# Third time chunk of a folded convolution in four row groups, the conformer half moved inside that stage, and expert rows gathered by token lists

## The chip, the cores and the metric

The kernel runs on one core of a Trainium2 chip, in one launch, all in fp32. The metric is the device time of the execution in microseconds (us); lower is better. A run's time is a little longer than the profile's span, which counts from the first to the last instruction.

## What is computed

A two-layer model on 528 tokens (16 meta tokens, 512 of input) of width 1024. Layer 0 mixes by latent attention and neighbourhood attention; layer 1 by a Hyena long convolution and a conformer convolution. Each layer ends in a mixture of experts. What the change touches is this part of the reference:

```python
def hyena_conformer_mixer(y, w_in, ...):                  # layer 1
    p = y @ w_in
    v, *gates = jnp.split(depthwise_conv(hy_in, short_w, short_b), HY_ORDER + 1, axis=-1)
    k_freq = jnp.fft.rfft(hyena_filters(T, ...), axis=0)
    z = v
    for o in range(HY_ORDER):                             # 2 orders
        z = gates[o] * fft_long_conv(z, k_freq[:, o], hy_bias[o])
    c = depthwise_conv(a * jax.nn.sigmoid(g), dw_w, dw_b)
    c = jax.nn.silu(layernorm(c, ln_g, ln_b))             # the conformer half
    return jnp.concatenate([z, c], axis=-1) @ w_out

def hierarchical_moe(y, ...):                             # both layers
    # softmax over 4 groups, the best one; its 8 experts, the best 2; then for each of 32 experts
    hid = jax.nn.silu(x @ w1[e]) * (x @ w3[e]) * gate
    out += hid @ w2[e]
```

## The kernel before

**Order of the work.** The program is a row of blocks. In a block each engine has its own stream, semaphores set the order between streams, and all engines meet at its end. The blocks that matter here are, in order: the output product of layer 0 (`out_phase`), routing (`route_phase`), the experts (`expert_phase`), the sum of expert outputs (`combine_phase`), the input products and short convolutions of layer 1, the long convolution (blocks with semaphores `c2_`), the output product of layer 1 with the conformer's layer norm in it (`c4_`, `c5_`), then routing, experts and sum once more.

**Routing and experts.** `route_phase` works out, per token, two experts, the rank of the token within each of them, and from counts per expert the slot `posi` in a list of 64-row tiles; experts with more than 64 tokens get an extra tile. POOL then scatters the normed rows (`xn`, the tile `rows`) to `xs_rows` in DRAM at `posi`, ten indirect DMAs in layer 0 and eight in layer 1, waits for all, and gathers them back in pairs of experts (`rows<-xs_rows`) into three buffers. PE turns a pair (line 586), ACT copies it to `m_xgT`, and `hidden` (lines 594, 595) multiplies by w1 and w3 in two column groups. `output` (612, 613) follows, and POOL scatters the result to `ys_rows`. Weights (3 MB an expert) come on SP's queue into a ring of six slots; four are filled in the block ahead, two in routing, and the load for expert 6 and each later one waits until expert 0 and its followers have been multiplied (`load_tile`). Earlier, both `xs_rows` and `ys_rows` are zeroed by 24 DMAs each.

**The long convolution** is done with dense Fourier tables on the folded sequence: 265 time rows, held in three chunks of 128, 128 and 9 rows (`FT` = 3), the third padded with zeros. `filters` makes a chunk of the filter, DVE and POOL decay and fold it (`fold_filters`, `FS`), `filter_spectrum` (lines 1819, 1825) multiplies all three chunks by the tables `dft` for five frequency groups `m` and two parities `g`, ACT scales the result to `CD` (1897), `turn_z` transposes the folded signal, `z_spectrum` (1839) does the same for it, DVE multiplies the spectra (`multiply_spectra`, six multiplications and sums an `m`, lines 1967 to 1974), `inverse` (1851) goes back to time and DVE unfolds. All of it runs for two orders. A logical fp32 matmul is two matmul instructions in the trace.

**The output block of layer 1** first computes the channel sums of `cc` for the layer norm (line 2049), then half of the output products (`hy`, line 2056) beside the norm's DVE and ACT steps, and after these the `cc` half, tile by tile, with the next norm's steps.

## Time and profile before

| | us |
|---|---|
| median of 3 runs | 1510.11 |
| lowest and highest | 1505.88, 1513.07 |
| the profiled execution | 1516.1 |
| its span | 1514.2 |
| PE busy | 1230.3 (81%) |
| PE weight load busy | 787.6 (52%) |
| DVE busy | 558.3 (37%) |
| ACT busy | 271.8 (18%) |
| POOL busy | 196.6 (13%) |
| granted TensorE clock | 0.907 |

The shares are means over stages with different limits. The profile's chain of what ended last reaches back only 29 us here, to the final sum, so the stages are read one at a time from windows and timelines.

### The profile page before, as it was taken

What the parts mean: (1) busy time and instruction counts of PE and PEld (TensorE: products, weight loads), DVE (VectorE), ACT (ScalarE), POOL (GpSimd) and SP (SyncE); (2) the same over time, 40 slices, a digit from 0 to 9 for tenths busy, and PEclk for the clock granted to TensorE, in tenths of its full rate; (3) what the DMA queues carried; (4) which work ended last, traced back from release to release, by engine and by line L of the source; (5) the groups of instructions that cost most, each with busy time, mean ns of one, the idle gap of its engine ahead of it and who ended that gap; (6) DMA issues with size and microseconds to landing.
All of it is one profiled execution on the core that took longest, in us unless ns stands there. A gap on an engine that the chain in (4) does not pass through costs nothing. (4 is left out here: it accounts for less than half of the span.)

```text
span 1514.2 us, 16121 instructions
## 1 busy us (share of the span) xinstructions
PE 1230.3 (81%) x6374; PEld 787.6 (52%) x6374; DVE 558.3 (37%) x1064; ACT 271.8 (18%) x510; POOL 196.6 (13%) x249
## 2 busy tenths in 40 slices
PE   6999898799559987863999969899897379988870
PEld 5785565445435554533788724444545345555540
DVE  2301476532402211117389952744522312211114
ACT  3001544411011111002122222011021011101101
POOL 1110121100032221112000020010000222211112
PEclk9999899899669999995999979999998589999996
DMA  8200159961469999946324000000470669999975
GB/s 263 92 15 1 17 160 323 308 279 73 173 227 410 417 418 418 418 196 220 94 70 149 9 0 0 0 0 1 157 305 0 263 250 418 418 416 418 415 248 188
DMA packets 72119, 312.31 MB, mean 206 GB/s; under 512 B 27528, under 2 KB 28040, under 8 KB 45352
## 3 DMA queue, kind: packets, MB, share of 16 engines
q1 hardware_dynamic: 57256, 276.80, 47.5%
q0 software_dynamic: 14464, 33.89, 6.2%
q8 instruction: 54, 0.88, 0.2%
q10 hardware_dynamic: 320, 0.52, 0.1%
q14 instruction: 25, 0.20, 0.0%
HBM read 299.97 MB, written 53.08 MB: 233 GB/s over the span
## 5 line engine op out<-in xcount | busy, mean ns | idle before, releaser
L594 PE MATMUL ps<-m_w,m_xgT 128*64 128x256 f32 x1056 | 251.1, 393 | 46.9 <-DMA m_w<-in_moe_w 41.7
L595 PE MATMUL ps<-m_w,m_xgT 128*64 128x256 f32 x1056 | 251.9, 394 | 0.0
L594 PEld LDWEIGHTS ps<-m_w,m_xgT 128*64 128x64 f32 x1056 | 147.0, 142 | 143.7 <-issue 83.0
L1662 PE MATMUL ps<-yT_c,c_w 128*128 128x264 f32 x640 | 147.0, 394 | 0.6 <-PEq L827 0.6
L595 PEld LDWEIGHTS ps<-m_w,m_xgT 128*64 128x64 f32 x1056 | 147.0, 142 | 0.0
L612 PE MATMUL ps<-m_w,m_hT 128*64 128x512 f32 x264 | 126.3, 601 | 16.9 <-issue 15.5
L1662 PEld LDWEIGHTS ps<-yT_c,c_w 128*128 128x128 f32 x640 | 124.0, 194 | 23.2 <-issue 1.5
L613 PE MATMUL ps<-m_w,m_hT 128*64 128x512 f32 x264 | 127.4, 605 | 0.0
L671 POOL DMA_INDIRECT ys_rows<-rows,m_y_rows x64 | 63.7, 995 | 368.4 <-DVE rows L642 363.1
L638 DVE COPY m_hT<-ps 128x128 f32<-128x128 f32 x66 | 19.2, 291 | 246.7 <-PE ps L604 246.7
L625 ACT ACTIVATE m_sg<-ps 64x256 f32<-64x256 f32 x66 | 24.8, 376 | 386.0 <-PE ps L595 386.0
L642 DVE COPY rows<-ps 128x512 f32<-128x512 f32 x66 | 45.7, 692 | 130.0 <-PE ps L613 130.0
L1706 DVE SCALAR_TENSOR_TENSOR cc<-glu,cf_w,cc 128x528 f32<-128x528 f32 x120 | 82.6, 760 | 0.0
L992 PE MATMUL ps<-yT_a,a_w 128*128 128x264 f32 (+2 forms) x352 | 80.7, 392 | 0.6 <-PEq L218 0.6
L586 PE MATMUL ps<-ident,rows 128*128 128x128 f32 (+1 forms) x272 | 40.9, 295 | 43.1 <-DMA rows<-xs_rows,m_x_rows 43.1
L992 PEld LDWEIGHTS ps<-yT_a,a_w 128*128 128x128 f32 x352 | 67.8, 193 | 13.0 <-issue 1.1
L186 PE MATMUL ps<-ident,rows 128*128 128x128 f32 (+1 forms) x152 | 28.7, 349 | 48.1 <-DVE rows L176 48.0
L661 POOL DMA_INDIRECT xs_rows<-rows,posi x18 | 17.2, 956 | 347.7 <-issue 347.7
L612 PEld LDWEIGHTS ps<-m_w,m_hT 128*64 128x64 f32 x264 | 30.7, 136 | 59.9 <-issue 56.5
L586 PEld LDWEIGHTS ps<-ident,rows 128*128 128x128 f32 (+1 forms) x272 | 34.1, 196 | 47.7 <-DMA rows<-xs_rows,m_x_rows 43.4
L305 PE MATMUL ps<-qkT,mT 128*128 128x512 f32 x128 | 56.7, 596 | 1.2 <-DVE h L329 1.2
L1819 PE MATMUL ps<-FS,dft 128*128 128x512 f32 x96 | 46.2, 645 | 11.7 <-POOL FS L1927 11.7
(324 smaller groups left out, 1701.3 us busy)
## 6 DMA issues: line engine op xcount, KB each, us to landing
m_w<-in_moe_w SPq DMA_DIRECT2D x198, 1024.0 KB, 25.8
xs_rows<-in_zeros SPq DMA_DIRECT2D x24, 512.0 KB, 16.1
ys_rows<-in_zeros SPq DMA_DIRECT2D x24, 512.0 KB, 40.0
c_w<-in_wc SPq DMA_DIRECT2D x20, 512.0 KB, 3.6
a_w<-in_wa SPq DMA_DIRECT2D x13, 512.0 KB, 5.6
qkT<-in_a_w_out SPq DMA_DIRECT2D x8, 512.0 KB, 50.0
wo_c<-in_c_w_out SPq DMA_DIRECT2D x8, 512.0 KB, 6.7
h<-in_x SPq DMA_DIRECT2D x4, 512.0 KB, 7.6
```

Source lines behind the costliest of these rows:

```text
L305: last = pe.matmul(ps[:, j % OUT_BANKS, :], x[:, k, cols(i - 1)], w, start=k == 0, stop=k == KC - 1)
L586: last = pe.transpose(xT_banks[:, c, rows_in], xc[:, c, :], ident[rows_in, rows_in])
L594: pe.matmul(ps[C, bank, 0:HID], x[:, c, :], w1[r][:, c, :], start=c == 0, stop=c == KC - 1)
L595: last = pe.matmul(ps[UP, bank, 0:HID], x[:, c, :], w3[r][:, c, :], start=c == 0, stop=c == KC - 1)
L612: pe.matmul(ps[C, 5, :], hT[:, c, :], w2[r][:, c, 0:512], start=c == 0, stop=c == 1)
L613: last = pe.matmul(ps[UP, 5, :], hT[:, c, :], w2[r][:, c, 512:D], start=c == 0, stop=c == 1)
L642: dve.tensor_copy(yb[:, u, :], ps[:, 5, :]).then_inc(s_yd, 1)
L671: pool.indirect_dma_start(ys_halves, bass.IndirectOffsetOnAxis(idy[:, e:e + 1], 0), yb[:, e % 2, :], None, bounds_check=2 * SLOTS - 1, oob ...
L992: last = pe.matmul(ps[:, 2 * s + n, 0:at.stop - at.start], wr[:, w, c, :], yT[:, c, at], start=c == 0, stop=c == KC - 1)
L1662: last = pe.matmul(ps[:, 2 * s + n, 0:HT], wr[:, j % R, c, :], yT[:, c, n * HT:(n + 1) * HT], start=c == 0, stop=c == KC - 1)
L1706: ins = dve.scalar_tensor_tensor(out=cc[:, c, :], in0=x, scalar=cw[:, c, k:k + 1], in1=cc[:, c, :], op0=ALU.mult, op1=ALU.add)
L1819: last = pe.matmul(ps[:, spectrum_bank(o) + g, :], dft[:, g, t, m * P:(m + 1) * P], FS[:, 4 * t + sources[m // 2], :], start=t == 0, stop= ...
```

## The change

It does four things.

1. **Third chunk in row groups.** The table rows of the third chunk (9, padded to 32) are loaded four times at partitions 0, 32, 64 and 96 (`dft_tail`; `hidf_tail`, `neg_time_tail`, and a signal tail in a spare part of `h` hold the matching copies). In `filter_spectrum` and `z_spectrum` the products of chunks 1 and 2 of two frequency groups come first, then four 32-row products of the third chunk, each on its own 32 partitions and into its own PSUM bank. The steps that made 9 rows of the third filter chunk now make 128. The signal's third chunk is one transposed item and not two. The semaphore that says that a spectrum is ready rises once per pair of frequency groups.
2. **Cross sums on POOL.** In `multiply_spectra` two of the four products are made first and POOL adds them (`cross_sums`), while DVE makes the other two in one instruction of twice the width and subtracts them.
3. **The conformer half inside.** Channel sums, layer norm, SiLU and the `cc` half of the output product (`conformer_out`, 32 logical products, added into `h` by `add_conformer`) move to the start of the long convolution's block, ahead of `filter_spectrum`. Its weights load at the block's start; those of the `hy` half load behind the last `z_spectrum`. The output block of layer 1 keeps the `hy` half alone.
4. **Token lists.** The blocks ahead of routing store the normed rows in token order to `xt_rows` (`store_rows`, SP). Routing counts ranks with five wider products in place of fifteen, compares each token's rank with 0 to 63 (`mine`), and multiplies that by token numbers (`tokens`) in 20 (layer 1: 16) logical products of 64 by 16, which gives the list of token rows for each expert pair. POOL gathers the first pair by it within the routing block, the second at the start of the expert block. The steps that find slots (`bases`, `extras`, `places`) move into the expert block, beside that. The ten (eight) scatters to `xs_rows` stay, but only rows of extra tiles are in bounds; the third gather waits for them. 16 of the 24 DMAs that zero `xs_rows` go. Constants of the lists are made once by DVE at the start of layer 0's output block (`own_places`).

The core of the diff:

```diff
+        def store_rows(sp, order):
+            for i, t in enumerate(order):
+                sp.wait_ge(s_xn, i + 1)
+                sp.dma_start(xt[P * t:P * t + rows_of(t), :], xn[0:rows_of(t), t, :]).then_inc(s_xt, 16)
...
+        def gather(pool, p, xg, s_x):
+            pool.indirect_dma_start(xg[p % XBUF], None, xt[:, :], bass.IndirectOffsetOnAxis(idx[:, p:p + 1], 0),
+                                    bounds_check=T - 1, oob_is_err=False).then_inc(s_x[p % XBUF], 16)
...
+                    pe.wait_ge(s_mine, 1)
+                    for n in used:
+                        by_pair = tokens[:, n, :].rearrange("p (a b) -> p b a", b=2)
+                        for half in range(2):
+                            last = pe.matmul(ps[CAP * half:CAP * half + CAP, LIST_BANK, 0:PAIRS], mine[:, n, :], by_pair[:, half, :],
+                                             start=n == used[0], stop=n == used[-1])
+                    last.then_inc(s_list, 1)
...
-                        pool.wait_ge(s_rows, 2)
+                        pool.wait_ge(s_rows, 1)
                         pool.wait_ge(s_sc, scattered)
-                        for p in range(XBUF + 1):
-                            gather(p)
+                        gather(pool, XBUF - 1, xg, s_x)
...
                     def filter_spectrum(pe, o):
+                        for pair_of in ((0, 1), (2, 3)):
+                            if o and pair_of[0]:
+                                pe.wait_ge(s_se, 2 * FC * o + 4)
+                            for m in pair_of:
+                                for g in range(2):
+                                    source = ((0, 1), (3, 2))[g][m // 2]
+                                    for t in range(FT - 1):
+                                        pe.matmul(ps[:, filter_bank(o, m) + g, :], dft[:, g, t, m * P:(m + 1) * P],
+                                                  FS[:, 4 * t + source, :], start=t == 0, stop=False)
+                            for m in pair_of:
+                                for g in range(2):
+                                    source, at = ((0, 1), (3, 2))[g][m // 2], tail_rows(2 * (m % 2) + g)
+                                    last = pe.matmul(ps[:, filter_bank(o, m) + g, :], dft_tail[at, m * P:(m + 1) * P],
+                                                     FS[at, 4 * (FT - 1) + source, :], start=False, stop=True)
+                            last.then_inc(s_sp, 1)
...
                     def _(pe):
+                        channel_sums(pe, cc, s_s1)
                         filters(pe, 0, 0)
                         turn_z(pe, 0)
-                        for t in range(1, FT):
-                            filters(pe, 0, t)
+                        pe.wait_ge(s_sq, 1)
+                        channel_sums(pe, sq, s_s2)
+                        filters(pe, 0, 1)
+                        pe.wait_ge(s_wc, 16 * HYC)
+                        pe.wait_ge(s_ms, 1)
+                        pe.wait_ge(s_out, HYC)
+                        for j in range(2):
+                            conformer_out(pe, j)
+                        filters(pe, 0, 2)
+                        for j in range(2, JOBS):
+                            conformer_out(pe, j)
+                        pe.wait_ge(s_cadd, JOBS)
                         filter_spectrum(pe, 0)
                         z_spectrum(pe, 0)
...
+                            for y in range(2):
+                                dve.tensor_tensor(tm[0:r, 2 + y, :], ps[0:r, bank + y, :], CD[0:r, 2 * m + 1 - y, :], ALU.mult).then_inc(s_half, 1)
+                            dve.wait_ge(s_half, 2 * n + 2)
+                            dve.sem_inc(s_cm, 1)
+                            dve_chain.link(dve, dve.tensor_tensor(tm[0:r, 0:2, :], z, CD[0:r, 2 * m:2 * m + 2, :], ALU.mult))
```

Three places show what moves. First PE in the routing of layer 0, from the rank counts to the first turned pair (`m_M` is the choice of experts, in the new kernel a part of `m_xgT`; `m_x_fresh` holds `mine` and `tokens`, and later gathered rows). Before:

```order
L425 MATMUL ps<-m_M,ones 128x32 x4
L426 MATMUL ps<-m_M,later 128x32
L428 MATMUL ps<-ones,m_M 32x1 x5
L431 MATMUL ps<-m_M,ones 128x32 x5
```

Now:

```order
L483 MATMUL ps<-m_xgT,later 128x160
L485 MATMUL ps<-m_xgT,ones 128x128
L485 MATMUL ps<-m_xgT,ones 128x96
L485 MATMUL ps<-m_xgT,ones 128x64
L485 MATMUL ps<-m_xgT,ones 128x32
L488 MATMUL ps<-ones,m_xgT 32x1 x5
L495 MATMUL ps<-m_x_fresh 64x16 x20
L499 MATMUL ps<-m_xgT,ones 128x32 x5
L474 UNCONDITIONAL_BRANCH
L806 UNCONDITIONAL_BRANCH
L609 MATMUL ps<-expert_tab,m_xgT 128x32
L610 MATMUL ps<-m_nt,expert_tab 32x1
```

The rows of before end a chain of fifteen count products of which the last four and one are shown; now there are five, the list's twenty follow, and the products for the bases (609, 610) stand behind the two branches, which are the block's end and the next one's start.

Second, POOL from routing to the first outputs of layer 0 (`xt_rows` are the stored token rows, `posx` the slots of extra tiles alone). Before:

```order
L648 UNCONDITIONAL_BRANCH
L661 DMA xs_rows<-rows,posi 3072x1024 x10
L653 DMA rows<-xs_rows,m_x_rows 128x1024 x5
L671 DMA ys_rows<-rows,m_y_rows 6144x512 x2
```

Now:

```order
L433 DMA m_x_fresh<-xt_rows,x_rows 128x1024
L474 UNCONDITIONAL_BRANCH
L112 ISA x10
L751 UNCONDITIONAL_BRANCH
L433 DMA m_x_fresh<-xt_rows,x_rows 128x1024
L761 DMA xs_rows<-rows,posx 3072x1024 x10
L433 DMA rows<-xt_rows,x_rows 128x1024
L433 DMA m_x_fresh<-xt_rows,x_rows 128x1024
L772 DMA ys_rows<-rows,m_y_rows 6144x512 x2
```

Two gathers now stand ahead of the ten scatters, and the third and fourth as well as the first stores of outputs behind them.

Third, PE from the start of the long convolution to the first inverse (`w3f` and `hidf` make the filters, `zt` and `h` hold the turned signal, `product` here the conformer's weights). Before:

```order
L1785 MATMUL ps<-w3f,hidf 9x512 x4
L1819 MATMUL ps<-FS,dft 128x512 x24
L1825 MATMUL ps<-FS,dft 32x512 x12
L1839 MATMUL ps<-zt,dft 128x512 x2
L1839 MATMUL ps<-h,dft 128x512
```

Now:

```order
L1924 MATMUL ps<-product,cc 128x512 x8
L1944 MATMUL ps<-w3f,hidf_tail 128x512 x4
L1924 MATMUL ps<-product,cc 128x512 x24
L1987 MATMUL ps<-FS,dft 128x512 x8
L1992 MATMUL ps<-FS,dft_tail 128x512 x4
L1987 MATMUL ps<-FS,dft 128x512 x8
L1992 MATMUL ps<-FS,dft_tail 128x512 x4
L2000 MATMUL ps<-FS,dft 32x512 x8
L2005 MATMUL ps<-FS,dft_tail 32x512 x4
L2023 MATMUL ps<-zt,dft 128x512 x8
L2029 MATMUL ps<-h,dft_tail 128x512 x4
```

The 24 full products of a filter spectrum are 16 full ones and 8 on 32 rows; 32 conformer products stand ahead of them.

## Rows read from the trace of the kernel before

**Rows 1.** The page: the span.

```profile
span 1514.2 us, 16121 instructions
```

**Rows 2.** Windows: stretch, its us, busy (count) by engine, clock, DMA share, GB/s.

```profile
392.20:436.20 44.00, 12.86 (x68) 12.08 (x68) 13.69 (x67) 2.72 (x4) 12.81 (x14) 0.50 0.67 257
442.40:658.00 215.60, 189.29 (x1358) 116.06 (x1360) 41.23 (x88) 26.47 (x45) 41.38 (x41) 0.99 1.00 409
...
869.00:902.20 33.20, 18.45 (x48) 7.15 (x48) 20.75 (x15) 10.96 (x13) 11.95 (x5) 0.76 0.00 0
902.20:931.60 29.40, 28.57 (x72) 11.37 (x72) 0.00 (x0) 6.93 (x11) 0.00 (x0) 0.95 0.00 1
931.60:963.30 31.70, 26.13 (x60) 10.60 (x61) 20.66 (x32) 2.01 (x2) 0.00 (x0) 0.95 0.00 0
998.50:1032.80 34.30, 33.21 (x97) 14.07 (x97) 4.76 (x12) 9.98 (x16) 0.00 (x0) 0.91 0.00 0
1032.80:1064.40 31.60, 29.96 (x77) 13.56 (x77) 20.66 (x32) 0.00 (x0) 0.00 (x0) 1.00 0.00 0
1081.70:1122.25 40.55, 38.31 (x96) 20.02 (x97) 12.14 (x9) 6.19 (x7) 0.00 (x0) 0.92 0.99 399
1178.60:1221.50 42.90, 12.86 (x68) 12.08 (x68) 13.47 (x66) 2.71 (x4) 10.98 (x12) 0.50 0.70 270
```

**Rows 3.** Timeline, routing of layer 0: start us, us, engine, line, operation, count, [idle before].

```profile
398.56 0.63 PE L426 MATMUL ps<-m_M,later 128*128 128x32 f32 x2 [6.58 <-DVE m_M L505]
405.73 2.34 PE L431 MATMUL ps<-m_M,ones 128*128 128x32 f32 x10
405.98 0.47 DVE L519 TENSOR_TENSOR m_pr<-m_OH,ps 128x320 f32<-128x320 f32 x1
...
411.62 0.17 DVE L545 CAST extra<-ps 1x17 int32<-1x17 f32 x1
414.15 1.16 POOL L661 DMA_INDIRECT xs_rows<-rows,posi  x1 [141.29 <-issue]
...
429.74 1.04 POOL L653 DMA_INDIRECT rows<-xs_rows,m_x_rows  x1 [3.34 <-DMA xs_rows<-rows,posi]
433.17 1.97 PE L586 MATMUL ps<-ident,rows 128*128 128x128 f32 x8 [22.04 <-DMA rows<-xs_rows,m_x_rows]
436.24 0.69 PE L594 MATMUL ps<-m_w,m_xgT 128*64 128x256 f32 x1 [1.10 <-ACT m_xgT L621]
```

**Rows 4.** Timeline, SP's queue: the first load for a freed ring slot.

```profile
442.39 0.33 SPq L368 DMA_DIRECT2D m_w<-in_moe_w  x1
```

**Rows 5.** Timeline: small loads of layer 1, and the layer norm in the output block.

```profile
726.12 1.11 PE L1646 MATMUL ps<-feat,w1f 33*64 33x265 f32 x4 [3.31 <-DMA hy_bias<-in_hy_bias]
...
1081.77 5.49 PE L2049 MATMUL ps<-cc,ones 128*128 128x264 f32 x16 [2.79 <-PEq L1775]
1088.04 2.36 DVE L2090 TENSOR_TENSOR cc<-cc,ln_mu 128x2112 f32<-128x2112 f32 x1
...
1106.71 3.45 DVE L2095 RECIPROCAL ln_mu<-ln_sq 128x528 f32<-128x528 f32 x1 [0.71 <-ACT ln_sq L2113]
1112.28 2.98 ACT L2117 ACTIVATE cc<-cc,ln_gb 128x528 f32<-128x528 f32 x4
```

**Rows 6.** Timeline of the long convolution: folding, filter spectrum, multiplying spectra.

```profile
875.62 2.29 DVE L1942 TENSOR_TENSOR tm<-ps,dec 128x2048 f32<-128x2048 f32 x1 [4.35 <-PE ps L1785]
882.22 3.37 POOL L1927 TENSOR_TENSOR FS<-fil_uv 128x1024 f32<-128x1024 f32 x1 [11.37 <-DVE fil_uv L1949]
...
902.24 22.42 PE L1819 MATMUL ps<-FS,dft 128*128 128x512 f32 x48 [8.75 <-POOL FS L1927]
...
937.27 2.48 DVE L1967 TENSOR_TENSOR tm<-ps,CD 128x512 f32<-128x512 f32 x4 [37.37 <-PE ps L1839]
```

**Rows 7.** Timeline, attention: products on all rows, and on two row groups.

```profile
204.43 1.06 PE L1301 MATMUL ps<-qkT 96*128 96x264 f32 x4
...
249.10 0.73 PE L1313 MATMUL ps<-nk_windows,nqT 64*128 64x272 f32 x4
```

More of the change, by code:

```diff
@@ L137, in build @@
         expert_tab = sb("expert_tab", [NE, NE + 1 + NX])
+        own = sb("own_places", [P, CAP + 2 * NT + NE + 4])
+        ranks, numbers = own[:, 0:CAP], own[:, CAP:CAP + 2 * NT]
+        half_rows = own[:, CAP + 2 * NT:CAP + 2 * NT + NE]
+        own_row, own_half, own_rank, own_place = (own[:, CAP + 2 * NT + NE + n:CAP + 2 * NT + NE + n + 1] for n in range(4))
         s_router = sem("router_loaded")
@@ L346, in out_phase, with own_places, do @@
             clear_norm()
+        def own_places(dve):
+            def do(ins):
+                dve_chain.link(dve, ins)
+            count = first[:, GROUPS + EXPERTS:]
+            dve.wait_ge(s_router, 16 * len(router_loads))
+            do(dve.tensor_copy(ranks[:, 0:NE], count))
+            do(dve.tensor_scalar(ranks[:, NE:CAP], count, float(NE), None, ALU.add))
+            do(dve.tensor_reduce(own_row, later[:, :], AX.X, ALU.add))
+            do(dve.tensor_scalar(own_row, own_row, -1.0, float(P - 1), ALU.mult, ALU.add))
+            do(dve.tensor_scalar(own_half, own_row, float(CAP), None, ALU.is_ge))
+            do(dve.scalar_tensor_tensor(out=own_rank, in0=own_half, scalar=float(-CAP), in1=own_row, op0=ALU.mult, op1=ALU.add))
+            do(dve.scalar_tensor_tensor(out=own_place, in0=own_rank, scalar=2.0, in1=own_half, op0=ALU.mult, op1=ALU.add))
+            do(dve.tensor_scalar(half_rows, count, float(P), own_place, ALU.mult, ALU.add))
+            do(dve.tensor_scalar(own_row, own_row, float(-FAR), None, ALU.add))
+            for k in range(2):
+                do(dve.tensor_scalar(numbers[:, k * NT:(k + 1) * NT], count[:, 0:NT], float(P), own_row, ALU.mult, ALU.add))
         class ExpertRing:
@@ L407, in route_phase @@
+            s_base, s_ind, s_extra, s_known, s_posx = sems("bases", "extras", "extra_experts", "extras_known", "extra_rows_placed")
+            stored_rows = 16 * (NT + (tiles if L else 0))
             col = lambda k: st[:, k, :]
@@ L427, in _ @@
+                    for k in range(1, NT):
+                        last = pe.matmul(cum[:, k * NE:], ones[:, :], chosen[:, 0:(NT - k) * NE], start=False, stop=k == NT - 1)
+                    last.then_inc(s_cum, 1)
                     for k in range(NT):
                         last = pe.matmul(ps[0:NE, 6, 0:1], M[:, k, :], ones[:, 0:1], start=k == 0, stop=k == NT - 1)
-                    last.then_inc(s_cum, 1)
+                    last.then_inc(s_nt, 1)
+                    pe.wait_ge(s_mine, 1)
@@ L436, in _ @@
-                    pe.wait_ge(s_ind, 1)
-                    pe.matmul(ps[0:1, 6, 0:1], ones[0:NE, 0:1], nt[:, :], start=True, stop=True)
-                    pe.matmul(ps[0:1, 6, 1:NX + 1], expert_tab[:, NE:NE + 1], ind2[:, :], start=True, stop=True).then_inc(s_xe, 1)
+                @block.gpsimd
+                def _(pool):
+                    pool.memset(fresh[:, 0, :], 0.0).then_inc(s_fresh, 1)
+                    pool.memset(fresh[:, 1, lists[1]:], 0.0).then_inc(s_fresh, 1)
+                    pool.wait_ge(s_fresh, 2)
+                    pool.wait_ge(s_xt, stored_rows)
+                    pool.wait_ge(s_idx, 1)
+                    gather(pool, 0, xg, s_x)
@@ L561, in expert_phase @@
                 sg, hd = al(tag + "sg", [P, HID]), al(tag + "hd", [CAP, HID])
                 hT = al(tag + "hT", [P, 2, CAP])
-                at, half, slot, place = (al(tag + n, [P, 1]) for n in ("at", "half", "slot", "place"))
-                count, absent, number = (al(tag + n, [P, NE]) for n in ("counts", "absent", "number"))
-                idx, idy = al(tag + "x_rows", [P, PAIRS], I32), al(tag + "y_rows", [P, NE], I32)
-                s_x = sems(*(f"x_{b}" for b in range(XBUF)))
+                absent, idy = al(tag + "absent", [P, NE]), al(tag + "y_rows", [P, NE], I32)
@@ L703, in _ @@
                     def _(pe):
+                        bases(pe)
                         turn_pair(pe, 0)
+                        extras(pe)
                         for e in range(NE):
@@ L1811, in filter_spectrum @@
[L1811 to L1821 removed]
+                        pe.wait_ge(s_fe, FT * (o + 1))
```

562 lines of the change are left out of this document (325 added, 237 removed).

## The prediction

> **What bounds the kernel now.** I read the span first [rows 1], then one window per stage [rows 2], then the timeline inside the stages that the change touches. No engine bounds the whole. Four kinds of stretch matter.
>
> The expert stretch of layer 0 (442.4 to 658) has a DMA share of 1.00 at 409 GB/s: it is bound by the weight stream. Its first load for a freed slot leaves SP at 442.39 [rows 4], when expert 0 has been multiplied. From then on 26 experts and one extra tile are streamed. So what is saved ahead of expert 0 moves the whole stream forward, as long as the stream has been idle: the ring's six slots are full before, and the bytes behind are the same.
>
> The two routing stretches (44.0 and 42.9 us) run with PE busy for 12.9 us, at the lower clock level (0.50), and nothing of the expert work under way [rows 2]. Their chain is in the timeline [rows 3]: fifteen count products from 398.56, ten more of another sum behind them, DVE's ranks from 405.98, slots done at 411.62, the first of ten scatters at 414.15, the first gather at 429.74 after 3.34 us of waiting for the scatters to land, PE's turn at 433.17, the first expert at 436.24.
>
> The long convolution alternates between PE and DVE. In 869 to 902.2 PE is busy 18.5 of 33.2 us while DVE and POOL fold; 902.2 to 931.6 is PE alone (28.6 of 29.4); in 931.6 to 963.3 PE has 26.1 and DVE 20.7, and DVE ends it. The second order repeats this at 998.5 and 1032.8 [rows 2].
>
> The output block of layer 1 spends 40.55 us (38.3 of them PE) before its second half starts [rows 2]. That second half keeps its form in the change; it only multiplies `hy` where it multiplied `cc`.
>
> **One unit.** The 60 matmul instructions of the window at 931.6 are busy for 26.13 us [rows 2], 0.435 each, so a logical product of 128 rows by 512 columns costs 0.87 at full clock.
>
> **Conformer moved in: +30.2 inside, -40.5 outside.** I lay the new start of the convolution out from 0. PE's channel sums come after a block change and so at the low clock, as now: 5.5 [rows 5]. DVE then needs a mean of 0.6 (a quarter of the 2.36 of a four times wider pass), the subtraction and the square, 2.36 each [rows 5]: 10.9. The first fold stands next on DVE: 6.6 until POOL starts plus half of 2.3 for its own last step [rows 6], 18.7. PE's filter products, turns and second sums fit beneath. Variance and root, with a table load on ACT that I estimate at 1.3: 20.6 to 21.2. From the reciprocal's start to the SiLU's end the block of now takes 1106.71 to 1115.26, 8.55 [rows 5]: 29.8. Only then can PE start `conformer_out`: 32 products by 0.87 is 27.8, a filter group between them 3.5. PE has waited about ten us; the filter spectrum of now, after 8.75 us of waiting, takes 22.42 for 48 instructions [rows 6] that cost 20.9 by the unit, so 1.5 more. The last add 0.8. `filter_spectrum` starts at 63.4 and not at 33.2. The second and third folds and POOL's sums lie beside the 27.8; were they not hidden they would cost 6 each. Outside, 40.55 goes, as the `hy` products now stand where the `cc` ones stood.
>
> **Row groups: -7.4 and -5.3 in the filter spectra.** The trace has no product on four row groups. It has the pair of two: four instructions on rows 0 to 63 and 64 to 127 take 0.73, four on all rows (nearly the same columns) 1.06 [rows 7]. With about 0.2 of start and end in both, two row groups run side by side. So a set of four 32-row products costs between 0.87 (all beside each other) and 3.5 (one after another); I take 0.95. The Trainium skill ("TensorE: Matmul & The Clock Gate", section "Measured speedup vs the span model") has four row tiles of 512 columns running 3.07 times as fast as in series. By that an estimate for a set is 1.13, and over the ten four-way sets the kernel would be some 2 us later; the attention rows agree in direction. Order 0: 16 products 13.9, two sets 1.9, the last frequency group with its two column groups in alternation 3.5 and 0.95, two ACT copies 1.5 and waits 0.2: 22.0 for 29.4. Order 1 uses four banks and so waits for four ACT copies between the pairs (3.0) and for two more ahead of the last group (1.5), then turns five items (3.5) and waits for a copy: 29.0 for 34.3.
>
> **Multiplying spectra: -4.6 and -3.8.** Four DVE products take 2.48 [rows 6]. Now per frequency group: two, 1.25; one of twice the width, 1.2; a subtraction, 0.65; four semaphore steps, 0.3; together 3.4. POOL's sum is half the width of the 3.37 one [rows 6], 1.7, and lies beside the wide product. If it didn't (bounds: 0 and 1.7 a group) ten groups would cost up to 8 more. A z pair is ready at 7.9 (eight products and a set), so DVE runs 8.1 to 14.9, then 15.8 to 22.6, and the last group to 26.8, POOL's two parts to 27.5. Before it took 31.7 and 31.6. In order 0 PE continues at 27.1, in order 1 at 27.8.
>
> **Small costs.** The small loads of layer 1 get four more; PE waits for the last of them now, 3.31 us [rows 5], and an issue on SP is 0.33 [rows 4] and a little between: +1.8. DVE's tail copies in the folds: +0.5. `own_places` (about twelve short DVE steps, beside PE's first products) and 13 more semaphores cleared after attention: +1.0. Sixteen zeroing DMAs less: nothing, they lie beside attention. Inside the convolution this gives 30.2 - 7.4 - 5.3 - 4.6 - 3.8 + 1.8 + 0.5 = +11.4; with -40.5 outside, **-29.1**.
>
> **Token lists: -20.4 and -20.3.** Counts: the thirty instructions of now take 398.56 to about 405, 0.22 each; ten take 2.2, and with the way to DVE it starts at 401.1. It multiplies and reduces (0.47 each [rows 3]) and compares at twice the width (0.95): 403.2. The list is 40 instructions with 64 columns of weights at the low clock. The rows have 2.34 for ten with 128 columns, 0.234 each [rows 3]; half the columns, two column groups in alternation: between 0.06 and 0.234, I take 0.13, 5.2: 408.4, and DVE's conversion ends at 408.9. A gather takes 3.43 from issue to PE's turn (429.74 to 433.17 [rows 3]), so rows are there at 412.3. PE meanwhile does the ten counts (2.34), changes block (1.0) and makes the bases (0.9): 412.7. From turn to first expert it is 3.07 [rows 3]: **415.8 for 436.2**, so 20.4. In layer 1 the list has 32 instructions and the replaced scatters were eight: about 22.6 for 42.9. `extras` waits on DVE behind the turn, but `ind2` is due at about 414, beside the turn. Behind DVE's `places` stands `hide` of expert 0, due six us later.
>
> **Sum.** -29.1 - 20.4 - 20.3 + 1.0 = -68.8. The profiled execution took 1516.1, its span 1514.2: it becomes 1447.3 and 1445.4. It lies 6 above the median of 1510.1, so the median becomes 1441.3; I write **1442**.
>
> **Rivals.**
>
> *The gain of the lists is partly given back in the first experts: 1450.* The third gather stands behind ten scatters on POOL. These keep their issue cost (414.15 to 429.74 less 3.34 is 12.25 for ten [rows 3]) though nearly all rows are out of bounds. Slots are ready at 416.2, so the gather leaves at 431.8 and lands at 435.3. PE wants the pair after three experts: 6.2 (436.24 to 442.39 [rows 3, 4]) and twice about 7 from 415.8, 436.0. The margin is under 1 us. Were it 4 late, four more would go in each layer: 1450.
>
> *The list is slow: 1449.* With 0.234 an instruction it takes 4.2 and 3.4 more.
>
> *The four row groups run one after another: 1463.* Each of ten sets costs 2.6 more, of which the z sets are partly hidden by DVE; about 21. For it: only two groups are seen in the trace. Against it: those two do overlap.
>
> *More gain: 1433.* The list's column groups run side by side (2.6 and 2.1), and the sums in the convolution go at full clock.
>
> *Slower than before: 1512 or more.* One mechanism: gathers by token number read rows that lie apart, in a stretch where the DMA engines have nothing to spare. The pair rows are 1056 of 4 KB, 4.3 MB of the 88 MB that 409 GB/s carry in 215.6 us [rows 2], 10.6 us of the stretch. To eat 68.8 they must cost 34.4 more a layer, 2.15 a pair, that is over four times what they do. Against it: a row's run of 4 KB is the same as before.
>
> **How the numbers follow.** About 0.5% (7.5 us) is what a measurement of this kernel can tell from no change. Forecast (1434 to 1449) 0.58; first experts give back 0.15; slow list 0.08; row groups in series 0.08; more gain 0.07; slower 0.04. The low end takes the case of more gain and the lower bound of the list, the high end the row groups in series: **1427 to 1465**. A slow list together with series would lie outside. Only the last case ends above 1502: faster 0.94, same 0.02, slower 0.04.
>
> **What would show it.** The first expert product should start 23 to 24 us after layer 0's routing block, and 22 to 23 in layer 1; between list and first gather nothing else on POOL. The stretch from the first ring load to the stream's end should stay at 215 us; if it is longer, the time went into the expert stretch. PE should show 32 products in a row ahead of the first filter spectrum, which starts some 63 us after the block; a set of four tails should take near 1 us, not 3.5. The spectrum multiplication should be 27 to 28 us long, with POOL's sums of 1.7 beside DVE. The output block of layer 1 should be about 57 us and start with `hy` products. I am wrong if the routing gain doesn't reach the end of the expert stretch, or the conformer costs more inside than the 40 us it frees.

## The result

On the same chip the kernel before took 1511.6 us (median of 4 runs) and the changed one **1472.8** (1470.9 to 1474.4): a ratio of 0.9735, interval 0.970 to 0.977. The forecast was 1442, with a range of 1427 to 1465. The direction was right, the size was not: of 69 us forecast, 39 came.

The page of the changed kernel answers [rows 1] with

```profile
span 1472.4 us, 16302 instructions
```

41.8 under the span of before. The windows by stage answer [rows 2]; the columns are the same:

```profile
388.70:411.60 22.90, 10.56 (x88) 9.73 (x88) 13.08 (x60) 2.75 (x5) 3.21 (x4) 0.50 0.72 286
417.00:642.00 225.00, 192.68 (x1374) 117.80 (x1372) 41.21 (x88) 26.56 (x46) 49.28 (x49) 0.98 0.98 397
853.90:915.70 61.80, 50.74 (x141) 25.64 (x141) 36.30 (x31) 18.02 (x20) 11.06 (x4) 0.92 0.10 37
915.70:938.00 22.30, 20.83 (x73) 7.51 (x73) 0.00 (x0) 6.26 (x11) 0.00 (x0) 1.00 0.00 0
1083.20:1143.40 60.20, 50.31 (x160) 31.18 (x160) 13.51 (x20) 9.17 (x17) 0.00 (x0) 0.79 0.62 253
1143.40:1167.20 23.80, 10.13 (x78) 9.30 (x78) 12.95 (x59) 2.72 (x4) 3.07 (x4) 0.50 0.73 288
1173.70:1400.00 226.30, 193.88 (x1372) 118.20 (x1372) 41.22 (x89) 26.76 (x46) 46.55 (x47) 0.98 0.98 396
```

Both routing stages shrank as forecast, to 22.9 and 23.8 us. The second row is the first warning: the stretch of the weight stream, which should have stayed at 215 us at 409 GB/s [rows 2], is some nine longer (225.0 for 215.6) and has a DMA share of 0.98 and not 1.00.

Cut at the first instruction of each stage, the two profiled executions differ like this. "Forecast" is the same cut through the terms of the prediction. A routing stage is cut at SP's first weight load in it; in layer 0 of the kernel before, ACT's first instruction stands 0.3 us ahead of that (392.27), and by it the first two rows would measure -3.6 and -21.1:

| stage (us) | before | after | forecast | measured |
|---|---|---|---|---|
| up to routing, layer 0 | 392.6 | 388.7 | +1.0 | -3.9 |
| routing to first expert, layer 0 | 43.7 | 22.9 | -20.4 | -20.7 |
| first expert to the sum of outputs, layer 0 | 244.5 | 251.3 | 0 | **+6.8** |
| sum of outputs, to layer 1 | 32.5 | 33.2 | 0 | +0.7 |
| input products, layer 1 | 155.8 | 157.8 | +1.8 | +2.0 |
| long convolution | 212.7 | 229.3 | +9.6 | **+16.5** |
| output block, layer 1 | 96.9 | 60.3 | -40.5 | -36.6 |
| routing to first expert, layer 1 | 42.9 | 23.8 | -20.3 | -19.1 |
| first expert to the last sum | 264.0 | 276.2 | 0 | **+12.2** |
| last sum | 28.6 | 29.0 | 0 | +0.3 |
| sum | | | -68.8 | -41.8 |

The 3.9 us ahead of routing aren't the change's: in eleven other profiles the same program up to there reached layer 0's output products at 307.6 to 314.2 us, in this one at 309.2, the kernel before at 313.8. From these products to ACT's first instruction of routing it is 78.5 us before and 79.5 now, the 1.0 of the forecast. Of the 27 us that lack, 19 went in the two expert stretches, 6.9 in the convolution and 3.9 in the output block.

**Routing of layer 0**, answering [rows 3] (timeline, all engines; start, duration, engine, line):

```profile
401.81 0.17 DVE L603 TENSOR_SCALAR x_rows<-ps 128x16 int32<-128x16 f32 x1 [1.32 <-PE ps L495]
402.98 1.19 POOL L433 DMA_INDIRECT m_x_fresh<-xt_rows,x_rows  x1 [12.62 <-DVE x_rows L603]
...
407.80 0.60 PE L609 MATMUL ps<-expert_tab,m_xgT 32*128 32x32 f32 x2 [3.75 <-PEq L474]
407.80 0.17 DVE L631 TENSOR_SCALAR m_xgT<-m_xgT 128x10 f32<-128x10 f32 x1 [5.82 <-PEq L474]
...
408.52 1.97 PE L689 MATMUL ps<-ident,m_x_fresh 128*128 128x128 f32 x8
...
411.59 0.69 PE L697 MATMUL ps<-m_w,m_xgT 128*64 128x256 f32 x1 [0.92 <-ACT m_xgT L724]
...
412.17 0.88 POOL L761 DMA_INDIRECT xs_rows<-rows,posx  x1 [1.69 <-DVE posx L649]
```

The first gather stands where the list is ready, with no scatter ahead of it. At line 474, the change of blocks, PE waits 3.75 us and DVE 5.82; I had allowed 1.0. The list itself was faster than allowed (40 instructions in 2.3 us, not 5.2), so the two misses cancel.

**The first experts of layer 0**: POOL and PE, and below them SP's queue with the loads of the weight ring:

```profile
426.92 1.03 POOL L433 DMA_INDIRECT rows<-xt_rows,x_rows  x1 [2.40 <-DMA xs_rows<-rows,posx]
...
435.26 1.97 PE L689 MATMUL ps<-ident,rows 128*128 128x128 f32 x8 [6.98 <-DMA rows<-xt_rows,x_rows]
437.16 1.12 PE L715 MATMUL ps<-m_w,m_hT 128*64 128x512 f32 x1
```

```profile
417.05 0.33 SPq L405 DMA_DIRECT2D m_w<-in_moe_w  x1
...
424.48 0.33 SPq L409 DMA_DIRECT2D m_w<-in_moe_w  x1
...
440.06 0.33 SPq L409 DMA_DIRECT2D m_w<-in_moe_w  x1
```

The third gather leaves after ten scatters and their landing. Its rows land 8.3 us later, and PE has waited for them for 6.98 us. Behind that turn stand on PE the output products of expert 1, and for these SP waits with the next w2 load (line 409): 15.6 us after the last one. In the kernel before the same two loads (line 372 there) lay 6.8 apart:

```profile
449.82 0.33 SPq L372 DMA_DIRECT2D m_w<-in_moe_w  x1
...
456.63 0.33 SPq L372 DMA_DIRECT2D m_w<-in_moe_w  x1
```

Layer 1 is the same: the gather leaves at 1182.65, PE waits until

```profile
1191.39 1.97 PE L689 MATMUL ps<-ident,rows 128*128 128x128 f32 x8 [6.42 <-DMA rows<-xt_rows,x_rows]
```

What this does to the stream is seen in windows of 20 us from the first ring load of layer 1, of the changed kernel,

```profile
1173.70:1193.70 20.00, 13.16 (x94) 8.93 (x96) 2.54 (x6) 2.44 (x5) 6.19 (x7) 0.91 0.83 306
1193.70:1213.70 20.00, 19.57 (x134) 10.87 (x130) 3.50 (x7) 2.66 (x5) 4.87 (x5) 0.92 0.78 314
```

and of the kernel before:

```profile
1227.60:1247.60 20.00, 19.14 (x142) 11.83 (x144) 3.95 (x9) 3.52 (x6) 4.08 (x4) 1.00 0.90 341
1247.60:1267.60 20.00, 19.57 (x144) 12.21 (x142) 4.22 (x9) 3.15 (x5) 4.05 (x4) 1.00 1.02 420
```

The last number is GB/s. The changed kernel moved (35 + 106) GB/s x 20 us less in these 40 us; at the 418 GB/s that the stream reaches when it is full, that is 6.7 us, which it never gets back. The same sum in layer 0 gives 6.5.

**The convolution**, PE's timeline, answering [rows 5, 6]:

```profile
853.90 3.80 PE L1916 MATMUL ps<-cc,ones 128*128 128x264 f32 x16 [3.43 <-PEq L1723]
...
880.93 9.72 PE L1924 MATMUL ps<-product,cc 128*128 128x512 f32 x16 [9.71 <-ACT cc L2113]
...
893.93 20.80 PE L1924 MATMUL ps<-product,cc 128*128 128x512 f32 x48
915.66 7.11 PE L1987 MATMUL ps<-FS,dft 128*128 128x512 f32 x16 [0.93 <-issue]
922.69 1.14 PE L1992 MATMUL ps<-FS,dft_tail 32*128 32x512 f32 x8
...
937.98 7.11 PE L2023 MATMUL ps<-zt,dft 128*128 128x512 f32 x16 [1.47 <-ACT CD L2096]
...
1003.03 10.13 PE L1987 MATMUL ps<-FS,dft 128*128 128x512 f32 x16 [3.29 <-POOL FS L2130]
...
1016.83 7.13 PE L1987 MATMUL ps<-FS,dft 128*128 128x512 f32 x16 [2.60 <-ACT CD L2096]
...
1064.21 16.02 PE L2044 MATMUL ps<-idft,product 128*128 128x265 f32 x64 [3.95 <-DVE product L2198]
```

The reader sees the three new things in it: the 32 logical products of the conformer (64 instructions) after 9.71 us of waiting for SiLU, the filter spectrum 61.8 us after the block's start, and eight tail instructions in 1.14 us.

### The profile page after: what moved, and what is told of

Same layout as the page of the kernel before. It is cut to its first block and busy times, and to the rows that moved or that the text cites. A ratio compares the mean times of both kernels' runs of the same rounds, so it can differ in the third digit from the quotient of the medians.

```text
span 1472.4 us, 16302 instructions
## 1 busy us (share of the span) xinstructions
PE 1202.0 (82%) x6394; PEld 772.4 (52%) x6394; DVE 559.7 (38%) x1058; ACT 270.7 (18%) x510; POOL 215.9 (15%) x264
## 5 line engine op out<-in xcount | busy, mean ns | idle before, releaser
L697 PE MATMUL ps<-m_w,m_xgT 128*64 128x256 f32 x1056 | 250.7, 393 | 47.1 <-DMA m_w<-in_moe_w 42.9
L715 PE MATMUL ps<-m_w,m_hT 128*64 128x512 f32 x264 | 129.0, 612 | 16.9 <-issue 15.5
L716 PE MATMUL ps<-m_w,m_hT 128*64 128x512 f32 x264 | 130.1, 616 | 0.0
L196 PE MATMUL ps<-ident,rows 128*128 128x128 f32 (+1 forms) x152 | 31.4, 374 | 47.7 <-DVE rows L186 47.5
L175 ACT ACTIVATE rows<-h 128x1024 f32<-128x1024 f32 (+1 forms) x23 | 24.3, 1056 | 181.8 <-DVE h L2301 84.0
L196 PEld LDWEIGHTS ps<-ident,rows 128*128 128x128 f32 (+1 forms) x152 | 27.0, 216 | 54.4 <-DVE rows L186 38.9
L724 ACT COPY m_xgT<-ps 128x1024 f32<-128x1024 f32 (+1 forms) x34 | 33.6, 987 | 91.2 <-PE ps L689 85.7
L2044 PE MATMUL ps<-idft,product 128*128 128x265 f32 x160 | 38.3, 398 | 4.0 <-DVE product L2198 4.0
```

What stands on the lines that cost most here:

```text
L196: last = pe.transpose(ps[:, bank + half, c * P:c * P + r], xc[:, 4 * half + c, :], ident[0:r, 0:r])
L697: pe.matmul(ps[C, bank, 0:HID], x[:, c, :], w1[r][:, c, :], start=c == 0, stop=c == KC - 1)
L715: pe.matmul(ps[C, 5, :], hT[:, c, :], w2[r][:, c, 0:512], start=c == 0, stop=c == 1)
L716: last = pe.matmul(ps[UP, 5, :], hT[:, c, :], w2[r][:, c, 512:D], start=c == 0, stop=c == 1)
L2044: last = pe.matmul(ps[:, 4 + 2 * (c % 2) + g, 0:FL], product[:, 2 * m + g, c * P:(c + 1) * P], idft[:, 2 * m + g, :], start=m == 0, stop=m ...
```

## Experiments

The ratios are against runs of the kernel before on the same chip, whose median was 1513 to 1514 us in the experiments; the changed kernel lies at 0.9735 of that (the result above), 1474 us.

**Two parts alone, and two suspects removed.** The theory after the traces: the third gather of a layer comes too late, and the stream pays for it. Rivals: the token rows themselves make the stream slower, or the stall costs only what the engines idle. For the convolution: the row groups work as seen, or the profile's modelled ends deceive.

Without scatters:

```diff
-for p in range(1, XBUF - 1):
+for p in range(1, XBUF):
     gather(pool, p, xg, s_x)
...
-for t in reversed(range(tiles)):
-    for k in range(2):
-        pool.indirect_dma_start(xs[:, :], ..., xn[0:r, t, :], ...)
...
-pool.wait_ge(s_sc, scattered)
-gather(pool, XBUF - 1, xg, s_x)
```

> The changed kernel, with the scatters of rows into xs_rows left out in both layers, so that the third gather (pair 2) is issued right behind the second; the rows of the extra tiles are never written, so their part of the output is left out. Theory (first experts): the third gather waits for ten (eight) scatters, lands 7 us after the PE wants it, and the weight stream starves with it; the traces show 7.5 us given back in layer 0 and 12.5 in layer 1. Then this kernel takes 1472.8 - 20 = 1453 us (1449 to 1457), and the idle time of about 7 us ahead of the third turn is gone in both layers. Rival (the stretch is longer because rows gathered by token number lie apart, or because of the order of the stream): the stall goes but the end doesn't move by more than 3 us: 1469 to 1473. Second rival (only what the engines idle comes back, 6.98 + 6.42): 1459.

Measured: **1458.5**, ratio 0.9625 (0.9605 to 0.9645), so 16 under the changed kernel; the 1453 that I expected was missed. No wait for the third pair is left in either layer, and from the first ring load to the sum of outputs it is 239.1 and 262.6 us, for 245.8 and 269.7: 13.8 in both layers together. The rival of slow rows falls: the stretches give the time back with the token rows still in use, and a gather lands in 8.9 and 8.6 us (medians of 22 and of 10 gathers) where those of before took 8.6 (of 32). Between "20" and "13.4" the traces decide for the second: the stall costs about 7 us a layer, what PE waits and what the stream loses. Layer 1 stays 4.6 longer than before (258.0); that part isn't the third gather's.

The lists alone (routing and experts changed; convolution and output block of before):

> The kernel before with the token lists alone: after's routing and experts, before's convolution and output block of layer 1. By the stages of the two traces the lists are worth 20.8 and 19.1 us up to the first expert, give 7.5 and 12.5 back in the expert stretches, and the stage ahead of layer 0's routing came 3.9 earlier: -23.8, so 1511.6 - 24 = 1488 us (1484 to 1492). By the prediction's terms (-20.4, -20.3, +1.0) it would be 1472. If the 3.9 us ahead of the routing belong to the noise of one execution, 1492.

Measured: **1493.3**, ratio 0.9844 (0.9814 to 0.9875), -21, just above the 1484 to 1492 that I expected.

The convolution alone (routing and experts of before):

> The kernel before with the changed convolution alone (row groups, cross sums on POOL, conformer inside, the output block without it); routing and experts are those of before. By the stages of the two traces: projections +2.0, convolution block +16.5, output block -36.6, sum -18.1: 1493.5 us (1490 to 1497). By the prediction's terms -29.1: 1482.5. If the parts act on each other (for one, if the lists' earlier start changed the convolution), the two single parts don't add up to the 38.8 of both.

Measured: **1493.6**, ratio 0.9853 (0.9829 to 0.9877), -21. The two parts add up to 42 for the 40 of both, equal within the intervals (some 4 us either way for each), so no sign that they hinder each other shows, and each falls short by itself: the lists give 21 of 40.7, the convolution 21 of 29.1 (its profile has 228.4 us from the convolution's start to the output block's first load, the changed kernel's 229.1).

All tails on one row group:

```diff
 def tail_rows(i):
-    return slice(32 * i, 32 * i + 32)
+    return slice(0, 32)
```

> The changed kernel, with the tail products of the spectra all on rows 0 to 31 (so that the odd ones read the wrong table: that part of the output is wrong); the instructions and their number are the same. Theory: on four row groups a set of eight tail instructions takes 1.14 us, on one it takes 8 x 0.435 = 3.5, 2.4 more; six sets in the filter spectra stand on PE's path (+14), four in the spectra of z partly beside DVE (+2 to +6): 1472.8 + 18 = 1491 us (1487 to 1495). Rival (the ends of the matmuls are modelled, and the groups don't run beside each other): no change, 1473.

Measured: **1502.9**, ratio 0.9928 (0.9904 to 0.9951), 29 over the changed kernel, with the same number of instructions; 18 were expected, so the range of 1487 to 1495 was missed upward. PE's timeline has for the set that took 1.14:

```profile
937.79 3.70 PE L1992 MATMUL ps<-FS,dft_tail 32*128 32x512 f32 x8
```

The row groups do run beside each other, 3.2 times as fast as in series, and device time shows it, not only the modelled ends. The convolution is 27.6 us longer: eight wide sets by 2.56 and four narrow ones by 0.9 are 24, less what DVE hides. The rest doesn't add up to the tenth, as single groups ran at another clock than in the changed kernel, most of them at a lower one (the channel sums 6.49 for 3.80, three groups of 16 products 8.56, 8.80 and 9.81 for 7.1), one at a higher (7.13 for the 10.13 at 1003.03).

**Three places for the gathers, and the cross sums.**

Third pair in another buffer (`xn` tile 4 for the rows, tile 0 for the y rows, everything computed):

```diff
-xg = [*(fresh[:, b, :] for b in range(XBUF - 1)), xn[:, 0, :]]
+xg = [*(fresh[:, b, :] for b in range(XBUF - 1)), xn[:, NT - 1, :]]
...
-yb = xn[:, NT - 1, :].rearrange("p (u n) -> p u n", u=2)
+yb = xn[:, 0, :].rearrange("p (u n) -> p u n", u=2)
```

> The changed kernel with everything computed; the third gathered pair goes into the last row tile of rows (of which only 16 rows are scattered, in layer 0, and none in layer 1), and the y rows go into tile 0, which the third pair had. So the third gather leaves after two scatters (layer 0) or none (layer 1), not after ten and eight. Theory: all that leaving out the scatters gave comes back with the scatters kept, 1474 - 15.5 = 1458 us (1455 to 1462), and PE's idle time ahead of the third turn goes in both layers. Rival (the eight scatters that now lie beside the first ring loads take DMA time or delay the first y rows): 1463 to 1470.

Measured: **1464.0**, ratio 0.9663 (0.9616 to 0.971).

Scatters of tile 0 first, the rest behind the third gather:

```diff
-for t in reversed(range(tiles)):
+for t in ([NT - 1] if tiles == NT else []) + list(range(NT - 1)):
+    if t == 1:
+        pool.wait_ge(s_sc, scattered - 16 * 2 * (NT - 2))
+        gather(pool, XBUF - 1, xg, s_x)
     for k in range(2):
         pool.indirect_dma_start(xs[:, :], ...)
...
-pool.wait_ge(s_sc, scattered)
-gather(pool, XBUF - 1, xg, s_x)
```

> The changed kernel with one thing other: the scatters of tile 0, whose place the third pair takes, are issued first, and the third gather right behind their landing; the other six scatters come after it. In layer 0 the gather leaves at about 420, 7 us earlier than now, and in layer 1 at 1173, 9 earlier. If the 8.3 us from issue to landing are those of a DMA queue filled by the ring's loads, layer 0 still lands at 426 to 428, in time; gain as with no scatters, 1459 us (1456 to 1463). If the landing takes 8.3 us whatever, layer 0 is just in time too, 1459 to 1462. Rival (the stall comes from the y rows behind the scatters): no gain, 1472.

Measured: **1463.7**, ratio 0.9681 (0.9643 to 0.9719). Both lie 8 to 11 under the changed kernel and just above the ranges expected, with intervals too wide to tell 1459 from 1464; they ran again below. (In layer 0 the two scatters of tile 4 and the two of tile 0 go ahead of the gather, in layer 1 the two of tile 0.) In both traces the wait for the third pair is gone, with all scatters still issued.

First gather at the start of the expert block:

```diff
 pool.wait_ge(s_xt, stored_rows)
-pool.wait_ge(s_idx, 1)
-gather(pool, 0, xg, s_x)
...
-for p in range(1, XBUF - 1):
+for p in range(0, XBUF - 1):
     gather(pool, p, xg, s_x)
```

> The changed kernel with the first gather moved from the end of the routing block to the start of the expert block. Now PE and DVE have nothing to do for 3.75 and 5.82 us at this change of blocks, and POOL is the last to arrive, with its gather. Theory A (the block ends late because POOL issued a DMA there): the change takes about 1 to 2 us, bases and places come 3 to 4 us earlier, the gather itself leaves 1 to 2 us later and the first turn begins within 1 us of now: total time the same within 3 us, since the turn waits for the rows either way; the scatters begin 2 us earlier and the stall of the third pair shrinks by that: 1470. Theory B (a change of blocks costs 4 us whatever stands before it): the gather leaves 4 us later, each layer's first expert 4 us later: 1480.

Measured: **1467.1**, ratio 0.97 (0.9655 to 0.9745); the total doesn't decide, the timeline does:

```profile
405.80 0.17 DVE L601 TENSOR_SCALAR x_rows<-ps 128x16 int32<-128x16 f32 x1 [1.32 <-PE ps L495]
...
408.33 0.60 PE L607 MATMUL ps<-expert_tab,m_xgT 32*128 32x32 f32 x2 [0.30 <-PEq L474]
...
410.13 1.18 POOL L433 DMA_INDIRECT m_x_fresh<-xt_rows,x_rows  x1 [15.79 <-issue]
...
413.67 1.97 PE L687 MATMUL ps<-ident,m_x_fresh 128*128 128x128 f32 x8 [4.55 <-DMA m_x_fresh<-xt_rows,x_rows]
```

PE's wait at line 474 is 0.30 and not 3.75: the 3.5 us belonged to the gather that POOL issues as the last thing of a block (theory A). But the gather leaves 4.2 us after the list, for 1.0, and the turn begins 7.9 after it, for 6.7. For the first expert neither place is free, and the end of the block is the better one by 1 us. For the stretch behind it the other place is better: POOL's scatters start earlier against the first expert, and in layer 1 the third gather leaves 7.4 us after the first expert (1176.83, 1169.41) and not 15.4 (1182.65, 1167.24). The wait for the third pair is gone there, and from the first ring load to the last sum it is 261.7 us for 269.7; in layer 0 the wait stays, 5.83 us for 6.98, and so does the stretch, 245.7.

Cross sums on DVE:

```diff
+for at, odd in parity_rows(m):
+    dve.tensor_tensor(product[at, 2 * m + 1 - odd, :], tm[at, 2, :], tm[at, 3, :], ALU.add).then_inc(s_cp, 1)
...
-cross_sums(0)
...
-cross_sums(1)
```

> The changed kernel with the cross sums of the spectra multiplication on DVE and not on POOL. Five groups in each of two orders, 0.69 us each and 1.5 to 2.3 for the last in halves, no longer beside the wide product: by the rows of the changed kernel 4 x 0.72 + 2.3 = 5.2 us an order less what PE's spectra hide, so +5 to +10: 1474 + 8 = 1482. Rival (DVE waits for PE's z spectra anyway): within 3 us of 1474.

Measured: **1478.1**, ratio 0.9757 (0.9718 to 0.9795). The intervals overlap; the convolution is 2.2 us longer in the trace (231.2 for 229.1, to the next block's first load), not 8. The trace shows what the 2.2 are made of. DVE takes 4.31 us for a frequency group and not 3.58. Multiplying the spectra is 1.1 and 2.8 us longer in the two orders, and the last inverse with its end 1.5. But the first 16 products of order 1's filter spectrum ran at full clock in this execution (7.13 for the 10.13 at 1003.03), which gives 3.0 back. So by this trace POOL's share is worth about 4 us in its place, and the total shows less of it because of the clock.

**The version with the earlier gather against the changed kernel, and the price of the conformer's products.**

> The changed kernel itself, beside the two versions with an earlier third gather, on one chip: 0.9735 of the kernel before, 1472 to 1476 us. Its output block of layer 1 took 60.5 us in one profile and 56.3 in those of two kernels that have the same block; if this is only the clock at which the block begins, either can show here.

Measured: **1476.7** (6 runs), ratio 0.9741 (0.9713 to 0.9769). The output block took 60.3 us again.

> Scatters of tile 0 first, the third gather behind them, in five rounds: 0.964 of before, 13 to 15 us under the changed kernel. Rival: the earlier runs flattered it, and it is within 5 us of the changed kernel.

Measured: **1457.2** (6 runs), ratio **0.9636** (0.9603 to 0.9669).

> The third pair in the last row tile, in five rounds: as the one with tile 0 first, within 3 us, since both land the third pair before PE wants it.

Measured: **1459.6** (6 runs), ratio 0.9654 (0.962 to 0.9688). Both beat the changed kernel and the one before beyond their intervals, and don't differ from each other. This is POOL in the first of them, behind three other scatters,

```profile
416.96 0.98 POOL L764 DMA_INDIRECT xs_rows<-rows,posx  x1 [0.31 <-issue]
419.88 1.03 POOL L433 DMA_INDIRECT rows<-xt_rows,x_rows  x1 [1.93 <-DMA xs_rows<-rows,posx]
421.22 0.99 POOL L764 DMA_INDIRECT xs_rows<-rows,posx  x1 [0.30 <-issue]
```

and this SP, with its w2 loads 6.8 us apart:

```profile
418.25 0.33 SPq L405 DMA_DIRECT2D m_w<-in_moe_w  x1
...
425.68 0.33 SPq L409 DMA_DIRECT2D m_w<-in_moe_w  x1
...
432.48 0.33 SPq L409 DMA_DIRECT2D m_w<-in_moe_w  x1
```

In the window where the changed kernel starves,

```profile
425.00:445.00 20.00, 12.59 (x84) 7.56 (x82) 2.37 (x6) 1.76 (x3) 5.12 (x5) 0.83 0.69 256
```

this version has

```profile
425.00:445.00 20.00, 19.48 (x145) 12.36 (x143) 4.12 (x9) 3.15 (x5) 7.86 (x8) 1.00 0.96 372
```

From the first ring load to the sum of outputs it takes 240.3 and 262.2 us, 5.5 and 7.5 less. Of the rest of its 16 to 20 us, the output block of layer 1 has 4.2 in the profiles: it came out at 56.0 us here and at 60.3 in the changed kernel's (below).

Conformer's output products and adds left out:

> The changed kernel with the 32 conformer output products and their adds left out (that part of the output is missing); sums, variance and SiLU stay. It prices the products where they stand. By the rows of the changed kernel PE would start the filter spectrum when the third fold's sum on POOL is done: fold 1 ends at 884, the third product 3.6 behind, fold 2 and POOL's sum about 891 to 893, against 915.7 now: -23 to -25, 1450 us. If the whole 27.8 us of products came back, 1446; if the fold were the bound anyway, 1460 or more.

Measured: **1432.4**, ratio 0.9458 (0.9434 to 0.9482). The total can't be used: without these products layer 1 routes its tokens otherwise and needs no extra tile (the trace has no load from `xs_rows` there), and its stretch from the first ring load to the last sum is 26 us shorter. The trace of the convolution can: the filter spectrum starts 43.7 us after the block, for 61.8, and the whole convolution is 16.5 us shorter. In both figures the channel sums at its start took 6.58 us for 3.80, so that the products cost 19 to 21 where they stand, a little under the 23 expected.

## Why the prediction was wrong

**The step that failed is that the stretch from the first ring load to the stream's end "should stay at 215 us", so that what is saved ahead of expert 0 "moves the whole stream forward".** The stream does start earlier (by 25.3 and 53.9 us in the two layers, with all that changed ahead of it), but its end doesn't follow in full: 7.5 and 11.7 us are given back between the first ring load and the sum of outputs. The main cause was named, as the rival at 1450 with a chance of 0.15, but it was left out of the sum on a margin of "under 1 us". Two of the numbers in that margin were wrong:

- *When PE wants the third pair.* I said after three experts, 20.2 us after the first. PE turns a pair one expert ahead, behind the hidden products of expert 2: 428.28 less 411.59 is 16.7. This was to be read in the kernel of before, and wasn't: the third turn stands there 17.3 us after the first expert's 436.24, before the output products of expert 1.

```profile
453.56 1.16 PE L586 MATMUL ps<-ident,rows 128*128 128x128 f32 x8
```

- *How long the gather takes to land.* I took 3.43 us, measured where the DMA share was 0.34 and the ring's loads hadn't begun [rows 3]. Here they were under way, the share was 0.97, and it took 8.3 and 8.7. The trace of before had this too, in its list of DMA issues: 32 gathers, median 8.6 us to landing, most of them beside the weight stream.

```profile
rows<-xs_rows,m_x_rows POOLq DMA_INDIRECT x32, 8.6
```

Together 3.5 + 4.9 = 8.4 us, against a margin of 0.7 and a gather that left 0.7 sooner after the first expert than thought: 7.0 late, and PE waited 6.98. The rival's price of 4 us a layer was also too small; leaving the scatters out or moving them gives back 5.3 to 7.7 a layer. The version with the third gather ahead, at 0.9636, is 56 us under the kernel before, for the 69 of the forecast.

**Layer 1 lost 4 to 5 more, and its cause stays open.** In all six runs with token lists and no wait for the third pair there, its stretch from the first ring load to the last sum is 3.7 to 4.6 us longer than the 258.0 of before, though the bytes moved in the first 200 us are the same within 0.3% (compared without scatters). In the kernel with the old routing it isn't (257.7). It lies about the loads of the two extra tiles: without scatters the first of them leaves 200.8 us after the first ring load, for 197.5 before, and the last sum comes 4.5 later. Layer 0, with one extra tile, has 1 to 2. No run here tells why.

**Convolution: +16.5 for +9.6.** By the prediction's own steps, each as a change against before:

| step | forecast | measured |
|---|---|---|
| block start to filter spectrum | +30.2 | +28.6 |
| filter spectra, order 0 / 1 | -7.4 / -5.3 | -7.1 / -1.8 |
| multiplying spectra, order 0 / 1 | -4.6 / -3.8 | -2.9 / -2.9 |
| folds between the orders | +0.5 | +1.2 |
| last inverse and end | 0 | +1.6 |

The start is right to 1.6 us, with its waiting time of 9.7 for "about ten"; the 1.6 is about what the channel sums took less, which I had at the low clock (5.5) and which ran at the full one (3.80). The filter spectrum of order 1 is the one large miss: PE stands idle for 3.29 us ahead of it, its 16 products then take 10.13 where they take 7.1 at full clock (1003.03), and that is 3.0 of the 3.5. I had counted the waits and not what the clock costs behind one. The kernel before pays as much in the same place, where 48 instructions that cost 20.9 by the unit took

```profile
998.49 23.79 PE L1819 MATMUL ps<-FS,dft 128*128 128x512 f32 x48 [2.91 <-POOL FS L1927]
```

so the 34.3 of before held this cost, and my 29.0 for the new order left it out. The same is behind the last inverse: PE stands idle for 3.95 us ahead of it, and its 64 instructions take 16.02 at a granted clock of 0.91 (1064.21). Before it was

```profile
1064.38 14.60 PE L1851 MATMUL ps<-idft,product 128*128 128x265 f32 x64 [1.64 <-DVE product L1974]
```

at 1.00, and that is 1.4 of the +1.6. The forecast had nothing for it. A frequency group of the multiplication takes 3.58 (forecast 3.4) and the last 5.0 (4.2).

**A set of tails.** I took 0.95, between bounds of 0.87 and 3.5; it takes 1.14. The experiment bears out that the sets run side by side; the rival "in series", 21 us, came out at 29 when it was made to happen.

The Trainium skill ("TensorE: Matmul & The Clock Gate", section "Measured speedup vs the span model") has four row tiles 3.07 times as fast as in series. The trace agrees: 3.70 by 1.14 is 3.2, and the estimate of 1.13 made from that page was nearer than the one from the attention rows.

**Output block: -36.6 for -40.5.** It took 60.3 us here, 60.2 to 61.4 in six other profiles with the same block, and 56.0 in five, near the 56.3 forecast. It isn't the code: one and the same kernel, the one with the third pair in another buffer, had 60.3 in its first profile and 56.0 in its second. The two lengths differ at the first products, behind the change of blocks. The changed kernel has

```profile
1083.16 2.76 PE L2284 MATMUL ps<-dft,hy 128*128 128x512 f32 x4 [2.94 <-PEq L1902]
...
1101.01 1.87 PE L196 MATMUL ps<-ident,rows 128*128 128x128 f32 x8 [2.17 <-DVE rows L186]
```

and the first run with tile 0 first

```profile
1073.13 1.96 PE L2285 MATMUL ps<-dft,hy 128*128 128x512 f32 x4 [2.94 <-PEq L1903]
...
1089.28 1.16 PE L196 MATMUL ps<-ident,rows 128*128 128x128 f32 x8 [2.18 <-DVE rows L186]
```

The waits are equal (2.94; 2.17 and 2.18) and the instructions are equal, but over the first 2.8 us the granted clock is 0.68 in the first and 1.00 in the second. This is 4 us that the profiled execution may or may not have. What decides it stays open; it may be part of why runs of one kernel spread over 10 us.

**Routing: the sum right, by luck.** -20.7 and -19.1 for -20.4 and -20.3, with two errors that cancel: the list 2.9 us faster, the change of blocks 2.8 to 4.1 slower. The experiment on the first gather shows what the change of blocks waits for.

## What to carry to other kernels

When a change brings a streamed stage forward, list every transfer that the stage needs in its first steps and ask, for each, when it can leave now and when its consumer really asks; a margin that was large because everything was late may be gone. Take the landing time of a transfer from a place where the DMA engines are as busy as they will be there, not from the quiet place where the trace happens to show it. And a wait on PE can cost what comes behind it at the low clock as well: 3.0 us behind the one of 3.29, nothing behind one of 2.60 soon after it (its 16 products took 7.13), and 4 us or nothing behind the same 2.94 at a change of blocks.

## What the runs showed of the hardware

- A gather of 128 rows of 4 KB landed 3.4 us after its issue with a DMA share of 0.34, and 8.3 and 8.7 with one of 0.97.
- Indirect scatters of which nearly all rows are out of bounds keep their pace on POOL: 1.28 us from one to the next, as those of before (1.26).
- With an indirect DMA as POOL's last instruction of a block, PE stood idle for 3.75 us at the block's end (5.13 in layer 1); with that gather moved into the next block, for 0.30 in both.
- Eight instructions over four row groups took 1.14 us, the same eight on one row group 3.70.
- One kernel had an output block of 60.3 us in one execution and of 56.0 in another. Behind the same idle time of 2.94 us the granted clock was 0.68 in one and 1.00 in the other.
